# Side work of a fused attention phase: gate products spread over sixteen units, three row finishes and two weight casts moved by some units

### What does this kernel compute?

```python
def _front(x, cond, ...):
    mod = silu(cond) @ w_ada + b_ada
    shift, scale, gate = split(mod, 3)
    h = _rmsnorm(x, norm_g) * (1 + scale) + shift
    u, v, g_a, c_q, c_kv, k_rope, g_b = _split_in(h @ w_in)
    a_out = _chunk_mlp(u, v, w_s, b_s, g_v) * silu(g_a)
    q = _rmsnorm(c_q, q_norm_g) @ w_uq
    ckv = _rmsnorm(c_kv, kv_norm_g)
    ...

# attention of 4 heads over 2048 latent and 512 cached keys, softmax in f32

def _back(x, gate, a_out, attn, g_b, w_o):
    y = concatenate([a_out, attn * silu(g_b)]) @ w_o
    return x + gate * y

# y_prompt = _rmsnorm(xp, final_g); y_sample = _rmsnorm(xs, final_g)
```

### Which lines change?

The gate products are made two places of the inner dimension at a time, at units 3 to 10 and 11 to 18, instead of four at a time at units 10 to 13 and 15 to 18. VectorE takes the first gate at unit 9 (12 before), the second at 17 as before, and writes the broadcast operand `scb` at unit 0 instead of 3. In the blocks of three rows `yfin` comes one unit later, except where that would be beyond unit 159 (row 14 stays at 159). Two of the eight `wog` steps move, from units 37 and 50 to 38 and 58. No work is added or removed.

```diff
+EIGHT = [(0, (0, 1)), (0, (2, 3)), (0, (4, 5)), (1, (0, 1)), (1, (2, 3)), (1, (4, 5)), (1, (6, 7)), (0, (6, 7))]
@@ side_plan
     for j in range(2):
-        for n, (ph, kcs) in enumerate(FOUR):
-            put("pe", 10 + 5 * j + n, "prod", ("gate", j), ph, kcs)
-        put("dve", 12 + 5 * j, "gate", j)
+        for n, (ph, kcs) in enumerate(EIGHT):
+            put("pe", 3 + 8 * j + n, "prod", ("gate", j), ph, kcs)
+        put("dve", 9 + 8 * j, "gate", j)
@@
-                put("dve", k0 + 16 if end else last + 4, "yfin", r)
-    for n, k in enumerate((22, 23, 30, 37, 42, 43, 50, 62)):
+                put("dve", k0 + 16 if end else min(last + 4 + (len(rows) == 3), 159), "yfin", r)
+    for n, k in enumerate((22, 23, 30, 38, 42, 43, 58, 62)):
         put("dve", k, "wog", n)
@@ vector_program
             for U in range(160):
                 pb, c = U // 20, U % 20
-                if U == 3:
+                if U == 0:
                     src = sc_f[:, :].rearrange("p (k j) -> p j k", j=2).unsqueeze(3)
```

### What did one profiled run look like?

How to read it: one execution, slowest core, us unless ns; L and a number is a source line. 1 busy time by engine, 2 the same in 40 slices (tenths; PEclk the granted TensorE clock), 3 DMA queues, 4 the chain that set the end, 5 groups by cost and what they waited for, 6 DMA issues and landing times.

```text
span 585.7 us, 11883 instructions; the slowest of 8 cores (581.3 to 585.7 us)
## 1 busy us (share of the span) xinstructions
PE 515.5 (88%) x3722; PEld 253.3 (43%) x3754; DVE 404.9 (69%) x548; ACT 380.1 (65%) x613; POOL 72.6 (12%) x71
## 2 busy tenths in 40 slices
PE   0138877998999999999999999999999999999894
PEld 0133334543544544544444444444444444544442
DVE  2222576296556557545787899989879797987956
ACT  3105568776584595565666777768777786867655
POOL 1442510450060060151100000000000000000000
PEclk9999989999999999999999999999999999999999
DMA  8999995052113100007692226220302122140424
GB/s 241 328 328 262 289 272 174 1 119 53 20 24 121 19 1 2 2 0 112 105 242 84 73 52 201 73 73 39 142 4 99 48 73 73 46 163 11 144 73 180
DMA packets 20058, 63.90 MB, mean 109 GB/s; under 512 B 4512, under 2 KB 5408, under 8 KB 17952
## 3 DMA queue, kind: packets, MB, share of 16 engines
q1 hardware_dynamic: 15264, 57.11, 29.4%
q0 software_dynamic: 4736, 6.03, 7.6%
HBM read 58.29 MB, written 10.88 MB: 118 GB/s over the span
## 4 chain that ended last, share of the span: by engine, by line
PE 70%; DMA 10%; DVE 7%; ACT 5%; issue 5%; POOL 1%; SPq 1%; DVEq 0%; ACTq 0%; POOLq 0%
PE p_A L685 14%; PE p_A L484 11%; PE p_M L685 9%; PE p_O L685 9%; DMA s_sgb<-w_in_ga 5%; PE p_O L484 5%; PE p_A L493 4%; DMA s_sgb<-w_ada 4%; DVE s_accD L1548 3%; PE p_O L493 3%; ACT s_PT L1118 2%; PE p_O L786 1%; PE p_A L686 1%; PE p_M L537 1%; PE p_M L786 1%
## 5 line engine op out<-in xcount | busy, mean ns | idle before, releaser
L1118 ACT ACTIVATE s_PT<-p_A 128x1024 bf16<-128x1024 f32 x160 | 163.1, 1024 | 59.6 <-PE p_A L686 48.6
L1548 DVE TENSOR_TENSOR s_accD<-s_accD,s_PT 128x1024 f32<-128x1024 f32 x126 | 154.1, 1223 | 9.8 <-DVE s_accD L1544 0.5
L685 PE MATMUL p_A<-s_QpT,s_ckvT 64*128 64x512 bf16 x320 | 116.3, 376 | 2.9 <-ACT s_PT L1118 1.4
L686 PE MATMUL p_A<-s_QpT,s_ckvT 64*128 64x512 bf16 x320 | 116.7, 378 | 0.0
L685 PEld LDWEIGHTS p_A<-s_QpT,s_ckvT 64*128 64x128 bf16 x320 | 29.7, 93 | 59.2 <-issue 49.0
L685 PE MATMUL p_O<-s_PT,s_ckv_tok 64*128 64x512 bf16 x160 | 47.9, 376 | 0.8 <-DVE s_yres L1517 0.6
L686 PE MATMUL p_A<-s_QrR,s_KrT 64*128 64x512 bf16 x128 | 48.1, 376 | 0.0
L686 PE MATMUL p_O<-s_PT,s_ckv_tok 64*128 64x512 bf16 x160 | 48.0, 376 | 0.0
L685 PE MATMUL p_A<-s_QrR,s_KrT 64*128 64x512 bf16 x128 | 48.0, 375 | 0.0
L685 PE MATMUL p_M<-s_PT,s_ckv_tok 64*128 64x512 bf16 x156 | 46.7, 375 | 0.2
L686 PE MATMUL p_M<-s_PT,s_ckv_tok 64*128 64x512 bf16 x156 | 46.8, 376 | 0.0
(11 more groups left out here) (358 smaller groups left out, 1187.2 us busy)
## 6 DMA issues: line engine op xcount, KB each, us to landing
s_xres<-xs SPq DMA_DIRECT2D x15, 512.0 KB, 3.7
ys<-s_yres SPq DMA_DIRECT2D x12, 512.0 KB, 2.7
s_xin<-xs SPq DMA_DIRECT2D x8, 512.0 KB, 6.3
s_wo_st<-w_o SPq DMA_DIRECT2D x8, 512.0 KB, 4.4
s_xin<-xp SPq DMA_DIRECT2D x4, 512.0 KB, 8.5
s_QpT<-w_ada SPq DMA_DIRECT2D x2, 1024.0 KB, 10.6
s_aout<-w_ada SPq DMA_DIRECT2D x2, 1024.0 KB, 16.3
s_sgb<-w_ada SPq DMA_DIRECT2D x2, 1024.0 KB, 21.7
```

What stands on the lines that cost most here:

```text
L685: pe.matmul(out_lo, lhsT=lhs_lo, rhs=rhs_lo, start=start, stop=stop, skip_group_check=True)
L686: return pe.matmul(out_hi, lhsT=lhs_hi, rhs=rhs_hi, start=start, stop=stop, skip_group_check=True)
L1118: act.activation(out=PT[U % NPT][:, :], in_=psA[U % 2][:, :], func=AF.Exp).then_inc(a_exp, 1)
L1548: dve.tensor_tensor(out=ad[:, :], in0=ad[:, :], in1=PT[U % NPT][:, :], op=ALU.add).then_inc(v_acc, 1)
```

### How long did it take before?

| | us |
|---|---|
| median of 3 runs (lowest, highest) | 587.63 (586.08 to 589.77) |
| profiled execution, its own time | 587.38 |
| its span on the slowest core (others 581.3 to 583.6) | 585.7 |
| TensorE busy | 515.5 (88%) |
| VectorE busy | 404.9 (69%) |
| ScalarE busy | 380.1 (65%) |

### What was predicted before the run?

TensorE was taken to bound the second phase almost everywhere. Gates 1.2, cast 1.1 and row 14 0.9 sum to 3.2 us, all on the path, rounded to 3: 584.6 us, range 582.4 to 587.0.

### What happened to the run time?

About level: a run takes 0.3% less time than it did.

| us | before | after |
|---|---|---|
| median of 20 runs | 587.0 | 585.57 |
| lowest to highest | 585.59 to 589.77 | 583.42 to 589.13 |
| span of the profiled execution, slowest core | 585.7 | 583.5 |
| first exponential, eight cores | 280.6 to 284.8 | 280.1 to 285.0 |
| first to last of the 160 exponentials, eight cores | 274.81 to 274.88 | 272.57 to 273.39 (median 272.64) |

The ratio of the times is 0.997, with a 95% interval of 0.9955 to 0.9984: 0.9 to 2.6 us less. The phase that the change touches has become 2.2 us shorter on six cores and 1.4 to 1.6 us shorter on two. Ahead of it the cores differ by up to 5 us within one execution, so the whole time is a blunt measure of a change of this size. The starts of the 160 exponentials are a sharp one: between cores of one kernel they mostly agree within 0.1 us.

The account below looks back on a forecast made before the run.

Parts of the forecast that it names:

- Spreading the gate products: Block 0, sixteen units: 25.6 us before, 24.2 after, 1.4 us less; net 1.2 us after the loss between the gates.
- the hand-over of the shared buffer: Between the gates: second gate's products wait for VectorE's 1.22 us, only 1.08 us of other matmuls between; about 0.2 us lost.
- The cast that left unit 50: Ahead of row 2's step: TensorE's 1.27 us wait nearly goes, cast at 58 mostly fills VectorE's slack; about 1.1 us won.
- The move of a cast from unit 37 to 38: Units 37 and 38: only swaps two neighbours, gain nothing.
- Row 14: Three-row blocks: row 14's step no longer runs behind row 13's finish, 1.19 us; about 0.9 us of 1.5 lost won.
- the store of row 12: Three-row blocks: comes later and holds the buffer row 14's step needs; in the strongest contrary case about 1.5 us lost.
- Rows 10 to 12: Three-row blocks: these rows show no wait such as that of row 15's products; nothing in the sum.

### Why was the prediction right about the time, and which of its terms were not?

The forecast was 584.6 us, 3 us faster, with 582.4 to 587.0 us as its range. The kernel became faster, 585.57 us against 587.0, a ratio of 0.997 (0.9955 to 0.9984), within 1%, as forecast. The gain of the medians is 1.4 us (0.9 to 2.6), under half of the forecast; in the phase that the change touches it is 2.2 us. That the time lies within 1 us of the forecast is in part luck. The forecast started from 587.6 us, the median of three executions, and twenty gave 587.0. And two things that it did not have, about 0.5 us each, made up for most of what the gates fell short: a wait before row 12's products, and a kernel before that was slower at the gates than the forecast took it to be.

**The main cause of the gain.** No work left the kernel. The gate products were spread over units in which TensorE had gaps, and at three other places TensorE waits less for VectorE: 0.33 us instead of 1.27 before row 3's first product, under 0.15 instead of 0.64 before row 12's, 0.85 instead of 1.35 before row 15's (on the six cores without a late store). From the first to the last exponential of the second phase a core takes 272.6 us (median) instead of 274.8. With the gate products spread and nothing else changed it takes 274.3, with only the two casts of the output weights moved 274.2, with only the final norms of the three-row blocks one unit later 273.9: 0.5, 0.7 and 0.9 us won, 2.1 together of the 2.2 that the whole change wins. Exponential n below is that of unit n. A row's step is VectorE's addition that empties the buffer of an output row's products (`row`), its finish the final norm (`yfin`), which the store follows.

**Spreading the gate products: mechanism right, size off.** The forecast took 1.26 us for a unit without side work, 1.94 for one with four places and 1.51 for one with two, so 25.6 us for sixteen units before and 24.2 after, 1.4 us less; thirteen of the sixteen units after do show 1.51 us. It took 0.2 us for the hand-over of the shared buffer from one gate to the next, net 1.2 us. The part won 0.5: from exponential 3 to 19 it was 26.05 us before and 25.53 after. Two holds were missed or too small in the sum:
- The hand-over cost 0.58 us (an exponential 2.09 us behind its neighbour instead of 1.51). The forecast set VectorE's 1.22 us against 1.08 us of other matmuls. The true chain is longer: the last product's own end comes 0.38 us behind its start, VectorE begins 0.10 us later, works for 1.23, and TensorE begins 0.14 us behind that, 1.85 us in all, where 1.27 us (298.14 to 299.41, worked out from the pairs at 0.216 us) would have passed between those products without a wait.
- The first product waited for its operand, a cast of 1.3 us that VectorE writes only behind its last steps of the first phase: 0.67 us (2.18 instead of 1.51). The forecast left out of the sum that the products now come so early that they meet this cast.

One more unit took 1.62 us instead of 1.51 (exponential 8). On the other side the kernel before was 0.45 us slower in this stretch than the forecast's 25.6, since some exponentials waited for VectorE's additions (1.32 us each, against 1.26 for a unit) and one unit with four places took 2.15 us instead of 1.94, for a cause that is not shown. Against the forecast's 25.6 us the 25.53 after would have been almost no gain.

With the gates one unit later and one empty unit between them both holds vanished and exponential 21 came 1.19 us earlier. The whole kernel then ran at 0.9931 of the time before (0.9908 to 0.9953). The two moves were not tried apart, but each hold went from its own place.

**The cast that left unit 50: right.** Forecast 1.1 us. TensorE's wait of 1.27 us for row 2's step shrank to 0.33, exponential 56 came 0.97 us earlier, and about 0.2 us was given back at row 3, whose step now stands behind the cast; the forecast had thought that slack enough. Net 0.75 in the whole change, 0.68 alone. The move of a cast from unit 37 to 38, forecast at nothing, moved no exponential from 21 to 40 against its neighbours by more than 0.01 us in the whole change.

**Row 14: about half of the forecast.** With row 13's finish behind row 14's step instead of ahead of it, the forecast was 0.9 us; six cores won 0.45 to 0.54, one lost 0.1 and one 0.3. The forecast named the store of row 12 as the thing that eats into the gain, and did see the buffer: row 14's step waits for it, by 0.56 to 0.66 us on six cores, by 1.22 on core 1 and 1.41 on core 0. The page of the kernel before has 2.7 us from issue to landing for such a store; the step began 3.0 to 3.9 us behind the end of row 12's finish. Yet on those six the store was hardly a limit. With row 12's finish alone put back to its old unit, the wait for the store and the spread between cores were gone, but exponential 157 still came 2.87 us behind 156, against 2.97 on core 4 and 3.77 on core 0. Row 14's step had 0.50 us to wait for its own products. Behind it comes the hand-over to row 15's products with no unit between, and TensorE still waits 0.7 us for it, so the 1.19 us that the new order on VectorE freed could not all be won.

The Trainium skill, page "DMA: Bandwidth & Descriptors", section "Anatomy of one DMA — SWDGE (gpsimd) path", puts the cost of a transfer on that path at a fixed 2.0 us, mostly the wait for the receipt of the last write, and its bytes at 436 GB/s. For 512 KB that is an estimate of 3.2 us, worked out from that page. These stores go by the hardware queue. From 538 to 563 us after, the medians of three stores are 2.9 us on core 4, below the estimate, and 3.5 on core 1 and 3.7 on core 0, above it. The row of core 1:

```profile
ys<-s_yres SPq DMA_DIRECT2D x3, 512.0 KB, 3.5
```

**Rows 10 to 12: wrong.** The forecast said that rows 10 to 12 show no wait like that of row 15. They do. TensorE before, core 1:

```profile
513.56 0.37 PE L685 MATMUL p_M<-s_w_gate,s_aout 64*128 64x512 bf16 x1 [0.64 <-issue]
```

and VectorE's step of row 11, before and then after, same core:

```profile
510.42 1.28 DVE L1468 SCALAR_TENSOR_TENSOR s_yres<-s_yres,s_rst,s_final_g_bc 128x1024 f32<-128x1024 f32 x1
511.62 1.22 DVE L1522 TENSOR_TENSOR s_yres<-p_M,s_xres 128x1024 f32<-128x1024 f32 x1
```

```profile
510.90 1.22 DVE L1523 TENSOR_TENSOR s_yres<-p_M,s_xres 128x1024 f32<-128x1024 f32 x1 [0.50 <-PE p_M L687]
```

Row 12's first product needs the buffer that row 11's step frees, and that step stood behind row 10's finish. With the finishes alone one unit later TensorE's wait is at most 0.2 us and 0.44 us are won here. The product began 0.72 us behind the end of the step, more than the 0.14 us at the gates; what filled that time is not shown, and the releaser said "issue". The exponentials nearby hid the wait: ScalarE had a square sum between exponentials 137 and 138, which lie 2.6 to 2.8 us apart in both kernels. What the products lost came out one unit later: exponential 139 is 1.53 us behind 138, 1.94 before. From 137 to 139 the change wins 0.53 us. This term was not in the sum, and it hides how far the gates fell short.

Sum as forecast: 1.2 + 1.1 + 0.9 = 3.2. Sum as measured, in the phase: gates 0.5, cast 0.75, row 12's products 0.5, row 14 0.5, less 0.1 given back at exponential 144, about 2.2 us on six cores and 1.4 to 1.6 on the two with a late store. What remains open is why the store of row 12 lands late on some cores and not on others: with the later finishes alone exponential 157 was alike on all cores (2.92 to 3.01 us behind 156), in the kernel after and in the one with the gates apart it was not (up to 3.77 and 4.40). The runs don't tell whether that is the other cores' traffic.

### What carries over to other kernels?

Where items of side work share one buffer, cost the hand-over as a whole chain, the last product's end, the wait, the reader's time and the wait back (1.85 us here), not as the reader's busy time (1.22). Try a unit left between two items; here that one empty unit and a later start won 1.2 us, more than the spreading of the products itself had (0.5). When a reader's step is moved forward in an engine's order, look for the next thing that it waits for (its own products, the store that frees its buffer) before counting the whole of the move. And a wait of TensorE could hide here in an exponential's normal rhythm when the other engine has a long job at the same moment, so look at TensorE's gaps too.

### What did the runs show of the hardware?

Across eight cores the same stretch of work took almost the same time: exponential 21 stood 32.04 us behind the first on all eight cores after, and 32.52 to 32.57 before. One store that is waited for spreads them at once, by up to 1.4 us at the same place (2.99 to 4.40 us with the gates a unit apart).

Two matmuls of 64 rows on the two halves of the array start 0.02 us apart, take 0.38 us each, and pairs follow at 0.216 us. That agrees with the Trainium skill, page "TensorEngine Tiling (Array Packing)", section "Key Properties", by which tiles can load weights and multiply in parallel.
